# Six feed-forwards in two phases: all gate and up units, then all down units

**Profile.** How to read it: one execution, slowest core, us unless ns; L and a number is a source line. 1 busy time by engine, 2 the same in 40 slices (tenths; PEclk the granted TensorE clock), 3 DMA queues, 4 the chain that set the end, 5 groups by cost and what they waited for, 6 DMA issues and landing times.

```text
span 1678.2 us, 28299 instructions
## 1 busy us (share of the span) xinstructions
PE 1648.7 (98%) x10133; PEld 1456.1 (87%) x10136; DVE 1206.1 (72%) x1675; ACT 939.0 (56%) x1526; POOL 94.7 (6%) x103
## 2 busy tenths in 40 slices
PE   9999999999999999999899999999999999999998
PEld 8999997799999999998779999986888888688887
DVE  7876796557666787676866876667686668867665
ACT  5655563555555565556754655457555556755553
POOL 0100012000000010002500100000000001100000
PEclk9999999999999999999999999999999999999999
DMA  8655555356566456545415565651475663236551
GB/s 295 204 199 187 163 177 166 98 176 200 188 187 187 150 200 203 184 151 176 141 54 174 203 207 187 187 178 50 138 227 190 191 191 133 81 127 225 189 190 59
DMA packets 79040, 285.95 MB, mean 170 GB/s; under 512 B 8816, under 2 KB 9200, under 8 KB 78720
## 3 DMA queue, kind: packets, MB, share of 16 engines
q1 hardware_dynamic: 77904, 281.12, 51.7%
q0 software_dynamic: 608, 3.15, 0.6%
q10 hardware_dynamic: 464, 0.82, 0.2%
HBM read 284.00 MB, written 1.05 MB: 170 GB/s over the span
## 4 chain that ended last, share of the span: by engine, by line
PE 89%; DVE 6%; ACT 3%; issue 1%; DMA 0%; POOL 0%; POOLq 0%; ACTq 0%; DVEq 0%; SPq 0%
PE ps L2144 26%; PE ps L2148 13%; PE ps L2028 13%; PE ps L2091 6%; PE ps L2089 6%; PE ps L2090 6%; PE ps L2122 3%; PE ps L2123 3%; PE ps L2124 3%; DVE wlo L1447 1%; DVE acts L1317 1%; ACT whi L959 1%; PE ps L1960 1%; PE ps L2585 1%; PE ps L2634 1%
## 5 line engine op out<-in xcount | busy, mean ns | idle before, releaser
L1447 DVE TENSOR_TENSOR wlo<-raw,whi 128x1024 fp32r<-128x1024 f32 x380 | 461.0, 1223 | 111.5 <-ACT whi L959 111.3
L2144 PE MATMUL ps<-acts,whi 128*128 128x512 f32 x2016 | 505.7, 393 | 0.2
L959 ACT ACTIVATE whi<-raw 128x1024 fp32r<-128x1024 f32 x380 | 394.4, 1049 | 73.6 <-PE ps L2148 73.6
L2144 PEld LDWEIGHTS ps<-acts,whi 128*128 128x128 f32 x2016 | 365.3, 189 | 67.9 <-DVE wlo L1447 0.6
L2148 PEld LDWEIGHTS ps<-acts,wlo 128*128 128x128 f32 x2016 | 275.0, 190 | 19.8
L2148 PE MATMUL ps<-acts,wlo 128*128 128x256 f32 x2016 | 281.0, 282 | 0.0
L1283 DVE TENSOR_TENSOR wlo<-raw,whi 128x1024 fp32r<-128x1024 f32 x152 | 184.1, 1237 | 74.8 <-ACT whi L829 74.4
L2028 PE MATMUL ps<-whi,acts 128*128 128x512 f32 (+3 forms) x772 | 221.5, 371 | 4.8 <-ACT arena L910 3.6
L829 ACT ACTIVATE whi<-raw 128x1024 fp32r<-128x1024 f32 x152 | 155.7, 1053 | 88.4 <-PE ps L2028 35.7
L968 ACT ACTIVATE hidden<-prob 128x256 f32<-128x256 f32 x132 | 55.2, 418 | 266.6 <-DVE prob L1463 266.6
L2089 PE MATMUL ps<-hid_hi,wlo 128*128 128x256 f32 x704 | 199.2, 283 | 0.0
(11 more groups left out here) (262 smaller groups left out, 2058.9 us busy)
## 6 DMA issues: line engine op xcount, KB each, us to landing
raw<-units SPq DMA_DIRECT2D x532, 512.0 KB, 4.2
arena<-mem_in POOLq DMA_DIRECT2D x2, 1024.0 KB, 8.1
x<-x_in SPq DMA_DIRECT2D x4, 256.0 KB, 5.0
arena<-mem_in POOLq DMA_DIRECT2D x4, 256.0 KB, 5.3
out<-x SPq DMA_DIRECT2D x4, 256.0 KB, 2.1
const<-const_in ACTq DMA_DIRECT2D x1, 560.0 KB, 3.4
row<-row_in ACTq DMA_DIRECT2D x1, 134.0 KB, 3.4
gain<-gain_in ACTq DMA_DIRECT2D x1, 76.5 KB, 3.8
```

Of the source, the lines that this page charges most:

```text
L959: nc.scalar.activation(whi[:, u % RING, :], raw[:, u % RAW, :], ACT.Copy).then_inc(hi_ready, 1)
L1447: V.tensor_tensor(wlo[:, u % RING, :], raw[:, u % RAW, :], whi[:, u % RING, :].bitcast(F32), ALU.subtract).then_inc(lo_ready, 1)
L2144: T.matmul(ps[:, bank, :], whi[:, slot, w], acts[:, k].rearrange("p e s -> p (e s)"), start=k == 0, stop=False)
```

**Starting point.**

| | before |
|---|---|
| median of 3 executions | 1681.66 us (1680.5 to 1684.52) |
| span of the profiled execution (its own time) | 1678.2 us |
| TensorE matmul busy | 1648.7 us, 98% |
| TensorE weight load busy | 1456.1 us, 87% |
| VectorE busy | 1206.1 us, 72% |
| ScalarE busy | 939.0 us, 56% |
| granted TensorE clock, mean | 0.999 |
| DMA | 285.95 MB, mean 170 GB/s |

**Computes.**

```python
def swiglu(h, w_gate, w_up, w_down):
    return (jax.nn.silu(h @ w_gate) * (h @ w_up)) @ w_down

for i in range(2):                      # first block
    x = x + 0.5 * swiglu(rmsnorm(x, ffn1_norm[i]), ...)
    ...                                 # a mixer with attention into the memory
    x = x + 0.5 * swiglu(rmsnorm(x, ffn2_norm[i]), ...)
# second block, twice: a mixer, then
#   x = x + norm(swiglu(norm(x, g_ffn_pre_2), w_gate, w_up, w_down), g_ffn_post_2)
```

**Change tried.** Each feed-forward now issues all 44 gate and up units, then its 22 down units. The hidden tiles of all 22 chunks, high and low part side by side, stay in a region of 128 x 11264 floats that other stages use at other times. In the four "half" feed-forwards the down weights are packed by output feature: the 176 tiles of 128 x 128 in the order (output tile, chunk), eight to a unit, and each high tile is multiplied with the 512 columns of the hidden tile's high and low part at once. Each output tile has a bank, the eight tiles take the four banks in turn, and VectorE adds the two halves of a bank into x as each tile ends; the next norm's splits and squares are issued among the down units. The two last feed-forwards keep their row form for the down units. ScalarE and VectorE loops over chunks are unrolled, with two unit splits per chunk in the gate phase and one per unit in the down phase; the split of the memory tokens is spread over ten chunks, one tile in each, where it took two chunks before.

```diff
+LANDS = [(CH * (k + 1) - 1) // PER for k in range(KD)]
+WHOLE = [k for k in range(KD) if CH * (k + 1) % PER == 0]
 # packing
-        for c in range(CH + 2):
-            if c < CH:
-                self.columns(gate[:, c * P:(c + 1) * P])
-                self.columns(up[:, c * P:(c + 1) * P])
-            if c > 1:
-                self.units.append(down[(c - 2) * P:(c - 1) * P])
+        for c in range(CH):
+            self.columns(gate[:, c * P:(c + 1) * P])
+            self.columns(up[:, c * P:(c + 1) * P])
+        if end == "half":
+            tiles = down.reshape(CH, P, KD, P).transpose(2, 0, 1, 3).reshape(KD * CH, P, P)
+            for a in range(0, KD * CH, PER):
+                self.units.append(tiles[a:a + PER].transpose(1, 0, 2).reshape(P, UNIT))
+        else:
+            self.rows(down)
 # TensorE
+                    def down_tiles(j):
+                        slot = down_unit(j)
+                        tiles = [divmod(PER * j + n, CH) for n in range(PER)]
+                        for n, (d, c) in enumerate(tiles):
+                            if d == 0:
+                                pe.wait_ge(hid_lo_ready, gu + c + 1)
+                            if c == 0 and d >= BANKS:
+                                pe.wait_ge(x_ready, KD * self.xs + d - BANKS + 1)
+                            T.matmul(ps[:, d % BANKS, :], whi[:, slot, n * P:(n + 1) * P],
+                                     hids[:, c].rearrange("p e s -> p (e s)"), start=c == 0, stop=False)
+                        for n, (d, c) in enumerate(tiles):
+                            ins = T.matmul(ps[:, d % BANKS, 0:S], wlo[:, slot, n * P:(n + 1) * P], hids[:, c, 0, :],
+                                           start=False, stop=c == CH - 1)
...
-                    with pe.Fori(0, (CH - 4) // 2) as i:
-                        for c in (4, 5):
-                            gate(c, U0 + 3 * c - 2, i)
-                            up(c, U0 + 3 * c - 1, i)
-                            down(c - 2, i)
+                    with pe.Fori(0, (CH - 4) // RING) as i:
+                        for c in range(4, 4 + RING):
+                            gate(c, i)
+                            up(c, i)
+                    if end == "half":
+                        for j in range(CH):
+                            down_tiles(j)
 # VectorE, a chunk
                         V.tensor_tensor(hid[:, c % 2, :], sil[:, c % 2, :], gate_up_rms[:, c % 2, 1, :],
                                         ALU.mult).then_inc(hid_ready, 1)
-                        if 0 in splits:
-                            lower(U0 + 3 * c + 5, i)
+                        if c > 0:
+                            self.split(1)
-                        V.tensor_tensor(hid_lo[:, c % 2, :], hid[:, c % 2, :], hid_hi[:, c % 2, :].bitcast(F32),
+                        V.tensor_tensor(hids[:, c, 1, :], hid[:, c % 2, :], hids[:, c, 0, :].bitcast(F32),
                                         ALU.subtract).then_inc(hid_lo_ready, 1)
-                        for n in (1, 2):
-                            if n in splits:
-                                lower(U0 + 3 * c + 5 + n, i)
+                        if c > 0:
+                            self.split(1)
 # VectorE, the down phase of a "half" feed-forward
+                    for j in range(CH + 2):
+                        for k in range(KD):
+                            if j == LANDS[k]:
+                                self.half(k, U0 + 2 * CH + j + 1)
+                        if j < CH - 2:
+                            self.split(1)
+                        for k in range(KD):
+                            if j == LANDS[k] + 1:
+                                self.low(x[:, k, :], low + k, k)
...
+                def half(self, k, used):
...
+                    for part in (slice(S, 2 * S), slice(0, S)):
+                        ins = V.scalar_tensor_tensor(out=x[:, k, :], in0=ps[:, k % BANKS, part], scalar=0.5, in1=x[:, k, :],
+                                                     op0=ALU.mult, op1=ALU.add)
```

More of the change, by code:

```diff
@@ L165, in model @@
     for i in range(2):
-        s.ffn(f"ffn1{i}", "ffn1_norm", 8 * i, "half", i, low=GAIN_AT["mix_norm"] + 8 if i == 1 else None)
+        s.ffn(f"ffn1{i}", "ffn1_norm", 8 * i, "half", i, low=GAIN_AT["mix_norm"] + 8 * i)
         if i == 0:
@@ L223, in out, with ffn @@
             self.memory(2, KEYS[1])
-    def ffn(self, name, *_, **__):
+    def ffn(self, name, _g, _k, end, *_, **__):
         n = int(name[-1])
@@ L887, in norm @@
                     start = self.u == 0
+                    if self.prepared:
+                        self.prepared = False
+                        return
                     for k in range(KD):
@@ L922, in norm_beside_keys @@
                 def norm_beside_keys(self, name, g, k0, m):
[L924 to L929, removed]
+                    self.prepared = False
+                    self.split(4)
                     self.evacuate(4, km, NARROW, f"mem{m}")
@@ L933, in memory_keys, with memory @@
                     self.g += 2
-                def memory(self, m, half):
-                    if half == 0:
+                def memory(self, m, n):
+                    if n == 0:
                         act.wait_ge(mem_landed, 64 + 16 * m)
[L939 to L942, removed]
+                        act.wait_ge(fold_ready, self.folds)
+                        self.folds += 1
+                    if 0 <= n < BANKS:
+                        nc.scalar.activation(sq[:, n], bank_of(mem_x, n), ACT.Square).then_inc(square_ready, 1)
+                    if 1 <= n <= KD:
+                        self.high(mem_x[:, n - 1, :], memory_gain(m) + n - 1, MEM_SLOT + n - 1)
                 def ffn(self, name, g, k, end, m=None, low=None):
@@ L954, in ffn, with chunk @@
                     self.split(2)
[L956 to L961, removed]
+                    def chunk(c):
                         n, bank = self.gu + c + 1, 4 + 2 * (c % 2)
-                        act.wait_ge(unit_used, i * RING + (U0 + (2 * (c + 1) if c < 3 else 3 * c)))
+                        act.wait_ge(unit_used, U0 + 2 * (c + 1))
@@ L983, in ffn @@
[L983 to L998, removed]
-                    self.used += 3 * CH
-                    self.gu += CH
-                    self.end(end)
+                        if c > 0:
+                            self.split(1)
@@ new lines, in chunk @@
+                        act.wait_ge(hid_ready, n)
+                        nc.scalar.activation(hids[:, c, 0, :], hid[:, c % 2, :], ACT.Copy).then_inc(hid_hi_ready, 1)
+                        if c > 0:
+                            self.split(1)
+                    for c in range(CH):
+                        chunk(c)
+                        if c == 0 and U0 == 0:
+                            act.dma_start(const[:, P:], const_in[:, P:]).then_inc(params_landed, 16)
+                            act.dma_start(row[:], row_in.partition_broadcast(P)).then_inc(params_landed, 16)
+                            act.dma_start(alpha[:], alpha_in).then_inc(params_landed, 16)
+                        if m is not None:
+                            self.memory(m, c - first_of_memory(m))
@@ new lines, in ffn @@
+                    self.gu += CH
+                    self.used += 3 * CH
+                    if end != "half":
+                        self.split(CH - 2)
+                        self.end(end)
+                        return
+                    self.xs += 1
+                    for j in range(CH + 1):
+                        if j < CH - 2:
+                            self.split(1)
+                        for k in range(KD):
+                            if j == LANDS[k] + 1:
+                                self.x_tile(k)
+                                self.high(x[:, k, :], low + k, k)
+                                if k % 2 == 1:
+                                    self.bank_square(k // 2)
@@ L1003, in end, with bank_square @@
+                    self.prepared = True
+                prepared = False
+                def bank_square(self, b):
+                    if b == 0:
+                        if self.folds:
+                            act.wait_ge(fold_ready, self.folds)
+                        self.folds += 1
+                    nc.scalar.activation(sq[:, b], bank_of(x, b), ACT.Square).then_inc(square_ready, 1)
                 def end(self, end):
                     self.xs += 1
+                    self.ends += 1
@@ L1263, in _ @@
             class Stages:
-                u = used = g = th = ea = xs = gu = jobs = steps = his = cols = spreads = sums_ = turns = squares = 0
+                u = used = g = th = ea = xs = ends = gu = jobs = steps = his = cols = spreads = sums_ = turns = squares = 0
+                halves = 0
+                prepared = False
                 def step(self, ins):
@@ L1429, in memory_keys, with memory @@
```

(168 more changed lines are left out.)

48 lines of the change are left out of this document (22 added, 26 removed).

**Predicted.** The prediction took TensorE to bound the kernel where the change acts: 1681.7 - 7.9 (down units) - 1.5 (ends) + 2.5 (VectorE stalls) = 1674.8 us. It forecast 1674.5 us, range 1667 to 1685.

**Outcome.** Run time went up by 0.85%.

| | before | after |
|---|---|---|
| median | 1681.08 us (4 runs) | 1696.28 us (1694.78 to 1696.64, 4 runs) |
| ratio to before | 1 | 1.0085, 95% interval 1.0073 to 1.0097 |
| span of the profiled execution | 1678.2 us | 1693.0 us (its own time 1694.78 us) |

A forecast was written before the change was run, and what follows sets the result against it.

The forecast's parts named there:

- the charge for VectorE: Gate phase: chunks that also split memory tiles exceed TensorE's 5.58 us, last hidden tile needed early; 2.5 us of stalls added.
- ring slots: Gate phase and start of down phase: ring slots absorb most of VectorE's excess, leaving 2.5 us of stalls.
- The price of a down unit: Four "half" feed-forwards: down units cost a gate unit's time, 0.09 us less each, 88 units, 7.9 us saved.
- VectorE's turn without a memory tile: Gate phase: about 5.4 to 5.5 us per chunk, just fitting TensorE's 5.58 us.
- the strongest rival: Gate phases: VectorE's turn 5.8 us, 0.22 us lost per chunk, 29 us, about 1702 us; slower by over 0.3% given 0.13.
- The ends: Feed-forward ends: next norm's residual sum, squares and split move beside the down phase; 1.5 us saved in all.
- the sum: Whole kernel: 1681.7 - 7.9 (down units) - 1.5 (ends) + 2.5 (stalls) = 1674.8 us.

**Why the prediction was wrong.**

The forecast was 1674.5 us and faster; the change measured 1696.28 us, 0.85% slower than before.

**The main cause.** The change leaves VectorE no room in the gate phase, and it puts the memory tokens' splits there: eight tiles in eight chunks (not ten), one each, in three of the six feed-forwards. A chunk takes TensorE 5.58 us. VectorE's turn, from the addition of one chunk's PSUM banks to the next, takes 5.45 us; with one memory tile it takes 5.85 us, and 6.90 us while GpSimd adds the memory tokens' squares. The lag stops TensorE first at the gate units, which wait for a PSUM bank to be added up, and then at the hand-off to the down phase, where the third down unit waits for the last hidden tile: 10.9 + 4.9 = 15.8 us over three feed-forwards. With these splits (ScalarE's and VectorE's) moved to the first three down units, the tiles kept in another buffer, and nothing else of the order changed, the kernel took 1682.67 us, 13.6 us less. A feed-forward of the change without memory tiles shows no such wait.

Before the change the same tiles came in two chunks, and TensorE lost nothing by them in the first feed-forward and 0.4 us in each of the two others. A chunk then had 8.47 us of TensorE's time for 6.59 us of VectorE's, so an excess was given back within a few chunks.

**The step that failed** is the charge for VectorE: ring slots were to absorb most of the excess, and 2.5 us of stalls were charged. The mechanism was named, its size was 15.8 us. Three things were missed. A slack of 0.13 us per chunk cannot give back eight excesses of 0.27 us and more before the hand-off. The ring of weight units does not help when the wait is for a PSUM bank, and there are only two chunks' worth of those. And three of the eight splits take 1.52 us, because VectorE's split, which reads two operands from SBUF, waits for GpSimd's addition to end (76.59 to 78.55 us against 77.31 to 78.83). The Trainium skill, in "SBUF — State Buffer", section "Who interferes with whom", says that a VectorE instruction with two SBUF inputs contends with a GpSimd instruction that reads SBUF, that the shared port pair is an exclusive lock, and that the order of issue decides who is blocked; the trace agrees, with 1.04 us added to 0.48 us for the split that started second. Such long splits were in the trace before the change too. There four splits of the first feed-forward, beside GpSimd's additions, took 4.24 us, and the next four 1.67 us:

```profile
70.64 4.24 DVE L1317 SCALAR_TENSOR_TENSOR acts<-arena,gain,acts 128x256 fp32r<-128x256 f32 x4 [1.25 <-ACT acts L861]
...
81.40 1.67 DVE L1317 SCALAR_TENSOR_TENSOR acts<-arena,gain,acts 128x256 fp32r<-128x256 f32 x4
```

The long splits alone are not the cause. With the splits moved behind GpSimd's additions, but still in the gate phase, all took 0.48 us, and the kernel still took 1693.34 us. The waits fell only from 15.8 to about 9.8 us, as GpSimd then lengthened another VectorE operation and the lag had fewer chunks to shrink in; a lower granted clock behind the hand-offs took back about 4.6 us (an estimate).

**The price of a down unit** was the second miss. The down units of the four "half" feed-forwards were priced like a gate unit, 2.79 us; they took 2.83 us, so 88 units gave 4.4 to 4.8 us instead of 7.9. And the down units of the other two feed-forwards, which were to cost the same as before, went from 2.75 to 2.81 us, a loss of about 2.4 us. Both come from where the hidden tiles lie. With the region's address alone changed from 184288 to 182592 the two paces became 2.77 and 2.75 us; on top of the moved splits this took the kernel from 1682.67 to 1674.34 us.

**VectorE's turn without a memory tile** was right: 5.4 to 5.5 us forecast, 5.45 measured, and gate units without memory tiles run at 2.79 us throughout. So the strongest rival, a plain turn of 5.8 us and a kernel of about 1702 us, did not happen; its mechanism did, in the chunks with a memory tile.

**The ends** gave somewhat more than was counted: the stages behind the third and fourth feed-forward are 1.5 and 1.1 us shorter, where 1.5 us were counted in all. A smaller loss was not seen ahead: a weight split now stands before the diagonal of the norm in the first chunk, and TensorE waits for it, 2.3 us in two feed-forwards and 0.9 us in three others.

That the kernel with the splits moved and the address changed took 1674.34 us, beside a forecast of 1674.5 us, is not a success of the sum: its terms differ (more from the down units, about 1 us at the hand-offs where 2.5 us were charged, and over 3 us at the diagonals, which the sum did not have).

**What to carry to other kernels.**

Splitting an interleaved loop into phases changes which engine is the tightest in each: compare the turns of every engine per phase, and move side work (here the memory splits) to the phase where its engine has room. When the slack per turn is 2%, ask where an excess can be given back before the next hand-off, and what the buffer is that runs out; a later place in the same phase leaves fewer turns to give it back. Look also at what an engine waits for inside its turn: 1.0 of VectorE's 5.45 us is idle time for ScalarE, and another order might free part of it (not tried). Price an operation of a known form by its own operands' place, not only by its shape.

**What the hardware showed that was not expected.**

- The pace of matmuls depended on the address of an operand in SBUF. With the hidden tiles at 184288, eight matmuls of 512 and eight of 256 columns took 2.83 us, at 182592 2.77 us; twelve of 512 columns with the hidden tile as weights 2.81 and 2.75 us. The first address is 32 bytes past a multiple of 64, the second a multiple of 64; only these two were tried, so that the 32 bytes are the reason is likely but not shown.
- A VectorE operation with two inputs in SBUF was lengthened by a GpSimd addition that ran at the same time: a split of 128 x 256 from 0.48 to 1.52 us, a product of 128 x 512 from 0.69 to 1.07 us. The chunk's addition, which reads one input from PSUM, kept its 0.68 us.
- With the memory splits late in the gate phase, TensorE sat idle for 1.84 us at each of three hand-offs, and the granted clock then averaged 0.61, 0.68 and 0.73 over 3.5 us (part of it at the level of 1.2 GHz). The change's own hand-off, with 1.71 us of idle, shows no such fall.
